# Two and three PSUM banks in turn: the order of the products in the input projections and in the feed-forward's first half

### What is the reference?

```
proj = x @ w_in                          # even: 27 column tiles of 128, odd: 14
mix  = heads(proj) @ w_out               # attention, HGRN2, pooling, indexer: not touched
x    = LN(ALPHA * x + mix)
ff   = (silu(x @ w1) * (x @ w3)) @ w2    # hidden width 2816 = 22 tiles of 128
x    = LN(ALPHA * x + ff)
```

### What was edited?

Other neighbours on PE.

In products the chunk loop goes inside: for each n and each of the three kinds of product, the three chunks follow each other, with the same weight tile and in three banks. All three wait for the tile's banks at its start. In make, gate and value are interleaved: for each n and kind of product, first gate's and then value's, with the same activations and in two banks. The number of products, of weight loads and of every other engine's instructions stays the same, and so does the order in which the terms of one output are added.

```diff
         def products(pe, m, u):
             pe.wait_ge(w_split, m + 1)
-            for c in range(NCH):
-                cols = slice(c * CH, (c + 1) * CH)
-                pe.wait_ge(evacuated, m * NCH + c + 1)
-                multiply(pe, acc[:, u, c, 0:CH], lambda n: (W.high[:, u, n], W.low[:, u, n]),
-                         lambda n: (X.high[:, n, cols], X.low[:, n, cols]), KT).then_inc(product, 1)
+            pe.wait_ge(evacuated, (m + 1) * NCH)
+            for n in range(KT):
+                for w, x in ((W.high, X.high), (W.high, X.low), (W.low, X.high)):
+                    for c in range(NCH):
+                        mm = pe.matmul(acc[:, u, c, 0:CH], w[:, u, n], x[:, n, c * CH:(c + 1) * CH], start=n == 0 and x is X.high and w is W.high,
+                                       stop=n == KT - 1 and w is W.low)
+                        if n == KT - 1 and w is W.low:
+                            mm.then_inc(product, 1)
...
                     pe.wait_ge(w13_split, f + 1)
                     for c in range(NCH):
                         pe.wait_ge(h_split, f * NCH + c - NCH + 1)
-                        for h_, sem in ((0, gate), (1, value)):
-                            half(u, c, c, h_, sem)
+                        for n in range(KT):
+                            for w in range(2):
+                                for xs in (X_high, X_low)[:2 - w]:
+                                    for h_, sem in ((0, gate), (1, value)):
+                                        mm = pe.matmul(up[:, h_, c, 0:CH], W13[u][:, w, h_, n], xs(n, c),
+                                                       start=n == 0 and w == 0 and xs is X_high, stop=n == KT - 1 and w == 1)
+                                        if n == KT - 1 and w == 1:
+                                            mm.then_inc(sem, 1)
```

### What does the profiler show before the change?

The page is one execution under the profiler, slowest core; times in us unless marked ns, Lnnn a source line. Parts: engine busy times, 40 slices in busy tenths (PEclk is TensorE's granted clock), DMA queues, the critical chain, the costliest instruction groups (busy, mean ns, idle before and its releaser), DMA issues. The chain is left out here.

```text
span 3477.4 us, 48758 instructions
## 1 busy us (share of the span) xinstructions
PE 3044.6 (88%) x19603; PEld 2744.7 (79%) x19603; DVE 1650.6 (47%) x3113; ACT 824.2 (24%) x1555; POOL 247.3 (7%) x279
## 2 busy tenths in 40 slices
PE   8998799969899999999995968245989999999995
PEld 8998466538799999999995955122589999999995
DVE  2111288737464443344444235888356443443336
ACT  2110166632432000000012112544433000000002
POOL 2000100005000000000002720011200000000000
PEclk9999899976799999999997985566889999999997
DMA  6222310040301111110102430000120111111101
GB/s 232 96 86 106 115 50 2 1 163 19 100 25 61 37 50 37 61 37 37 49 1 67 131 107 1 0 1 1 50 73 18 68 52 47 37 38 49 59 15 50
DMA packets 63288, 193.64 MB, mean 56 GB/s; under 512 B 7812, under 2 KB 32292, under 8 KB 53792
## 3 DMA queue, kind: packets, MB, share of 16 engines
q1 hardware_dynamic: 58176, 172.86, 14.1%
q0 software_dynamic: 3904, 12.46, 1.2%
q10 hardware_dynamic: 1008, 5.41, 0.4%
HBM read 159.68 MB, written 35.36 MB: 56 GB/s over the span
## 5 line engine op out<-in xcount | busy, mean ns | idle before, releaser
L163 PE MATMUL f_up<-f_x_high,f_w_first 128*128 128x352 f32 x1056 | 350.3, 332 | 22.8 <-issue 22.8
L165 PE MATMUL f_up<-f_x_high,f_w_first 128*128 128x352 f32 x1056 | 347.2, 329 | 0.0
L164 PE MATMUL f_up<-f_x_low,f_w_first 128*128 128x352 f32 x1056 | 345.0, 327 | 0.0
L163 PE MATMUL f_up<-f_x_high,f_w_second 128*128 128x352 f32 x1056 | 344.7, 326 | 0.0
L165 PE MATMUL f_up<-f_x_high,f_w_second 128*128 128x352 f32 x1056 | 342.6, 324 | 0.0
L164 PE MATMUL f_up<-f_x_low,f_w_second 128*128 128x352 f32 x1056 | 340.3, 322 | 0.0
L834 DVE TENSOR_TENSOR f_gated<-f_silu,f_up 128x352 f32<-128x352 f32 x120 | 62.5, 521 | 578.2 <-PE f_up L165 578.2
L163 PE MATMUL f_down<-f_h_high,f_w_high 128*128 128x352 f32 x960 | 313.5, 327 | 14.6 <-DVE xT_sb L871 5.7
L164 PE MATMUL f_down<-f_h_low,f_w_high 128*128 128x352 f32 x960 | 308.9, 322 | 0.0
L165 PE MATMUL f_down<-f_h_high,f_w_low 128*128 128x352 f32 x960 | 308.8, 322 | 0.0
L848 DVE TENSOR_TENSOR xT_sb<-xT_sb,f_down 128x352 f32<-128x352 f32 x384 | 198.6, 521 | 160.7 <-PE f_down L165 160.7
(11 more groups left out here) (454 smaller groups left out, 5953.1 us busy)
## 6 DMA issues: line engine op xcount, KB each, us to landing
f_raw<-w SPq DMA_DIRECT2D x66, 1024.0 KB, 4.9
pe<-pe_y SPq DMA_DIRECT2D x27, 528.0 KB, 2.9
pe_raw<-w_in_e SPq DMA_DIRECT2D x27, 512.0 KB, 3.9
po<-po_y SPq DMA_DIRECT2D x14, 528.0 KB, 2.9
po_raw<-w_in_o SPq DMA_DIRECT2D x14, 512.0 KB, 4.2
xT_sb<-xT ACTq DMA_DIRECT2D x4, 1056.0 KB, 11.4
ro_x<-po SPq DMA_DIRECT2D x8, 528.0 KB, 3.6
y<-xT_sb SPq DMA_DIRECT2D x3, 1408.0 KB, 5.2
```

Source lines behind the costliest of these rows:

```text
L163: pe.matmul(out, wh, xh, start=n == 0, stop=False)
L164: pe.matmul(out, wh, xl, start=False, stop=False)
L165: return pe.matmul(out, wl, xh, start=False, stop=n == depth - 1)
```

### How fast was the old version?

| what | us |
|---|---|
| three executions | 3469.76, 3473.62, 3483.65 |
| median | 3473.62 |
| the profiled execution | 3479.08 |
| its span, first to last instruction | 3477.4 |
| PE busy in it | 3044.6 (88%) |
| DVE, ACT, POOL busy | 1650.6, 824.2, 247.3 |
| mean granted TensorE clock | 0.907 of full |

### What happened to the run time?

The changed kernel takes 3488.67 us in the median of 17 executions, the kernel before 3473.62 us beside it, also of 17. Forecast was 3480.5 us, 6.9 longer.

A forecast was written before the change was run, and what follows sets the result against it. PE, busy 3044.6 of 3477.4 us, was taken as the bound. Pitch 0, waits 0, silu +5.6 and projection ends +1.3 gave +6.9 us, a median of 3480.5 us; forecast range 3468 to 3494, overall range 3456 to 3506.

The forecast's parts named there:

- Bank: Projections and feed-forward: a PSUM bank shared by neighbouring products does not slow PE, so changing banks gains 0.
- The two first tiles: Each projection's first tile already changes bank every third product; 160.0 against 158.9 ns (odd), 158.9 against 159.0 (even).
- F: Rival: the shared bank is the brake, every changed product runs at 147 ns; 3356 us, chance 0.10.
- At an unchanged pitch: 0: The 8568 products that change places in projections and feed-forwards keep their start-to-start time; cost 0.
- Rival S: Changing bank, or moving chunk with it, costs 3.3 ns a product in projections and feed-forward; 3509 us, chance 0.16.
- Rival M: f_up's pitch depends on order, not bank, and falls 3.4 ns to 159.0; 3461 us, chance 0.12.
- Waits on evacuated: In products, one wait for all three banks of a half; earlier evacuations are long over; cost 0.
- steps between f-tiles: From one make to the next, a bank is needed again only 23 us later, so the delay is covered.
- no DMA changes place: No DMA, SP, POOL, DVE or ACT instruction changes place.
- The silu: Ahead of each use and the last phase, silu no longer hides behind value's products: 20 x 0.28 = +5.6 us.
- Ends of the projections: After each projection's last product ACT evacuates three chunks in a row: +0.67 us each, together +1.3 us.

The follow-up runs named there:

- e3: Kernel before with only the banks alternating between neighbouring products, operands in the old order; pitches 159.1 ns (even projection) and 162.3 ns (f_up), executed once, no ratio.
- e5_align: Kernel before with 32 unused bytes ahead of the feed-forward's weight buffers; ratio 0.9958, 15 us less.
- e6: Kernel before with 32 unused bytes ahead of the feed-forward's weights and make in the changed kernel's order; ratio 0.9971.
- e1: Kernel before with the new order in the input projections only, make unchanged; ratio 1.0028, +9.7 us.
- e2: Kernel before with the new order in make only, projections unchanged; ratio 1.0004 [0.9991, 1.0016], +1.4 us.
- e7: Kernel before with 32 unused bytes between weights and activations of the input projections; projections at 160.0 and 160.1 ns, executed once, no ratio.
- e13: Kernel before with 224 unused bytes ahead of the feed-forward's weight buffers; ratio 0.9936, median 3451.55 us.

### Why was the prediction right, and where its sum was off?

- Bank: right. The two first tiles that were read as a test gave the answer that e3 gives: banks in turn move the pitch by nothing, and F falls. The test was weak, though: in a stretch of 37 products a count that is off by one is worth 4 ns, as much as it looked for.
- "At an unchanged pitch: 0": this is the term that was mis-sized. It measured +8.0 us in the projections and -6.6 us in f_up. The step that failed is the conclusion from the bank to the pitch: that only a shared bank could give the change something to win or lose there. The first tiles could speak for the bank alone, since in them, as in all later tiles of the old order, the activations' place moves once in three products; the new order moves it at every product. Rival S had the right direction for the projections and even named the moving chunk as a cause beside the bank, at 2808 x 3.3 = 9.3 us where 8.0 were measured, but it had f_up slower too. Its source, the odd first tile's 160.0 ns, was chance: ten profiles have that first tile in the same order and layout, and from start to start eight of them show 158.8 to 159.0 ns, as here in e5_align (49 products later, instructions in time), that of before 160.0 and that of the changed kernel 161.2.

```profile
1851.82 0.32 PE L163 MATMUL po_acc<-po_x_high,po_w_high 128*128 128x352 f32 x1
...
1859.60 0.32 PE L164 MATMUL po_acc<-po_x_low,po_w_high 128*128 128x352 f32 x1
```

Rival M had the right direction for f_up, at a third of its size. Its objection, that the places in memory do not move, holds for the buffers but not for which places follow each other, and with the weights moved by 32 bytes the gain is gone (e6).
- Waits on evacuated and the steps between f-tiles at 0: right; no such wait shows up. That no DMA changes place holds for the order alone: a store waits for its tile's three evacuations, and in the changed kernel it and the weight load behind it on SP come some 0.7 us later. The last section says what that may cost.
- The silu: +5.6 forecast, +4.8 measured, in the place and by the chain that was named, 0.23 to 0.27 us a time for 0.28.
- Ends of the projections: +1.3 forecast, +0.9 measured. The forecast took three whole activations of 0.465 us and two hops; three in a row take 1.18 us.
- The terms measured are 7.1 us and the runs show 12.2 [9, 16]. The two profiled projections differ by more than their terms (even 318.5 to 324.3 us, odd 170.1 to 174.5, together 10.1 against 8.9); the 9 products more at the half clock in the odd one are 1.2 us. e1 alone measures 9.7 with an interval from 5.6. The feed-forward's terms, -1.8, lie within e2's interval. So 2 to 9 us are not assigned to a place. Two candidates come and go from one execution to the next, the half clock of the last phases and the wait of the last section; no run here shows how often they come in either kernel.

So a change of under 0.5%, on the longer side, came out as forecast, by a sum whose largest entries, +8.0 and -6.6, were not in it and nearly cancel. That part is luck; the waits are not.

### What carries over to other kernels?

Read the pitch of a full PE from length over count in each stage, and compare stages of the same shape: a stage that is 2% slower than another with equal operands is a question about where its operands lie, and a few unused bytes answer it faster than a new order of the products. Which place is best had to be tried; no rule came out of these runs. When an order of products is changed, list what else changes with it (which operand follows which, when a bank is complete), since here the intended part, the change of bank, moved the pitch by nothing and the two others made the time. Chains that end together push the work behind them out from under PE: look for the one place where no other work covers it.

### What did the runs show that I had not expected?

- The pitch of 128 x 352 products at the full clock ranges from 158.9 to 162.4 ns in the projections and f_up, with nothing but the operands' places and order changed; with all places equal within 512 bytes the odd projection runs at a steady 160 ns, in either order. Why the places matter, and why no stretch comes near the 147 ns that are half of the lower clock's 294, is not shown.
- One part of the run to run spread of this kernel (3466 to 3486 us) is a single wait of PE in the even projection, near 82 us, for the split of a weight tile. In 10 of the 14 profiles it is there with 4.9 to 6.2 us, before among them; in e2, e5, e7 and e13 it is absent. With it the even projection takes 318.5 us (before), without it, in the same order and layout, 311.6 to 311.7 (e2, e5, e13). In the waits of the kernel before it is this row (waiting us in total, times, longest):

```profile
PE pe_acc L163 <- DVE pe_w_low L157: 5.2, 1, 5.2
```

It goes with a race between two DMA issues, SP's load of the weight tile and GpSimd's copy of win_s_old. Instructions in time, in the kernel before, in e2 and in the changed kernel:

```profile
60.41 0.62 POOL L138 DMA_DIRECT2D win_s_old<-win  x1
60.60 0.34 SPq L205 DMA_DIRECT2D pe_raw<-w_in_e  x1
```

```profile
60.21 0.34 SPq L205 DMA_DIRECT2D pe_raw<-w_in_e  x1
61.07 0.62 POOL L138 DMA_DIRECT2D win_s_old<-win  x1
```

```profile
60.22 0.62 POOL L138 DMA_DIRECT2D win_s_old<-win  x1
61.33 0.34 SPq L205 DMA_DIRECT2D pe_raw<-w_in_e  x1
```

In all 14 profiles the wait is there when the copy is issued first (the tile of before is used from 85.03 us on, 24 us after its load was issued) and absent when the load is (in e2 it is used at 70.13). The order of the products is not neutral in this: the load is issued at 60.2 to 61.0 us in the eight profiles with the old order in the projections, four of them with the wait, and at 60.9 to 61.3 in the six others, all of them with it. So the changed kernel may lose this race more often, which would be part of the time that is not assigned above. With 14 single executions that is not shown.

Two single profiles can therefore differ by more than the effect that they are to show; the pitches, read within a long stage, do not suffer from it.
